# Two transformer blocks on one core: the attention gate's projection made of rounded parts and run before the scores, the pointwise product run behind them

## What was changed

The attention gate's two blocks become four more cut halves. Their three products run right after the convolution gate's blocks, before the queries and keys are turned. The pointwise product, which stood among the softmax's parts, is spread anew: its first 512 columns come right behind the scores, for both tiles, and the last bank behind the turn of tile 1's weights. Keys are now evicted by VectorE; GpSimd cuts more halves and makes `silu_low`. VectorE takes the maxima of tile 0 before it evicts tile 1's scores. Places of several tensors in memory change with it (not shown in full).

```diff
-        OF_Q, OF_LOW, OF_K = 1, 2, 3
-        BY_VEC = 2
+        OF_Q, OF_K = 1, 2
+        BY_VEC, BY_POOL = 2, 23
...
-            for half in cut_halves[BY_VEC:-1]:
+            for half in cut_halves[BY_VEC:BY_POOL] + conv_halves[0:3]:
                 eng.wait_ge(half_high, half.number)
                 eng.tensor_tensor(half.low, half.cut(wide[half.block % NS], half.k),
                                   half.high.bitcast(F32), ALU.subtract).then_inc(pool_low, 1)
+            eng.wait_ge(silu_high_set, 1)
+            eng.tensor_tensor(silu_low[:], acc, silu_high[:].bitcast(F32), ALU.subtract)\
+               .then_inc(silu_low_set, 1)
...
-            for k in range(22):
+            for k in range(26):
...
-            def projected(to):
-                w = wide[pe.slot()]
-                for t in range(T):
-                    tokens(to, w, xT, t)
-                release.append((to.full, to.n))
...
             conv_to_tokens(1)
+            for block in range(12, 14):
+                split_projected(to_act, block, x_parts)
+            wait(ln_ready, 1)
+            to_features(to_act, lambda t: convT[:, t])
             wait(qk_ready, OF_Q)
             to_features(to_vec, lambda t: qk[:, t].rearrange("p m d -> p (m d)"))
             wait(qk_ready, OF_K)
-            to_features(to_act, lambda t: qk[:, T + t].rearrange("p m d -> p (m d)"))
-            wait(qkT_set, 2)
-            scores(0)
+            to_features(to_vec, lambda t: qk[:, T + t].rearrange("p m d -> p (m d)"))
...
-            to_features(to_act, lambda t: convT[:, t], (ln_ready, 1), 8)
+            wait(qkT_set, 1)
+            scores(0)
             scores(1)
             scores_read.left_by = (vec_full, to_vec.n)
-            projected(to_act)
-            projected(to_act)
-            soft_to_keys(0, to_vec)
-            turned0.append((vec_full, to_vec.n))
             wait(silu_low_set, 1)
             conv_product(0, 0)
+            conv_product(1, 0)
+            release.append((vec_full, to_vec.n))
+            soft_to_keys(0, to_vec)
+            conv_product(0, 1)
             values(0)
-            conv_product(0, 1)
             soft_to_keys(1, to_act)
             weights_read.left_by = (act_full, to_act.n)
-            conv_product(1, 0)
+            conv_product(1, 1)
             release.append((vec_full, to_vec.n))
             values(1)
             y_features(0)
-            conv_product(1, 1)
-            release.append((vec_full, to_vec.n))
...
-            for c in range(0, HEADS, 2):
-                b = mine.take()
-                do(cp(qT[:, c:c + 2, :], view(ps[b], 0, (2, S))), vec_free)
-            e.sem_inc(qkT_set, 1)
...
+            for dst in (qT, kT[0]):
+                for c in range(0, HEADS, 2):
+                    b = mine.take()
+                    do(cp(dst[:, c:c + 2, :], view(ps[b], 0, (2, S))), vec_free)
+            e.sem_inc(qkT_set, 1)
+            for t in range(T):
                 for maps in bank_heads(t, MAPS):
...
-            for t in range(T):
                 do(e.tensor_reduce(mx[:, t], tiles[t], AX.X, ALU.max))
...
             weigh(0)
-            vec_half(v, conv_halves[2])
+            conv_part(0, 0)
             vec_half(v, conv_halves[3])
-            keys(0)
+            conv_part(1, 0)
+            keys0()
             v.answer()
             weigh(1)
-            conv_part(0, 0)
             conv_part(0, 1)
+            vec_half(v, out_halves[0])
+            conv_part(1, 1)
             sub_norm(0)
             merged(0)
-            conv_part(1, 0)
-            vec_half(v, out_halves[0])
-            attended(1)
+            vec_half(v, out_halves[1])
             y_features(0)
-            vec_half(v, out_halves[1])
-            sub_norm(1)
-            conv_part(1, 1)
-            merged(1)
             for half in out_halves[2:4]:
                 vec_half(v, half)
+            sub_norm(1)
+            merged(1)
...
+            act_half(a, next(nxt))
+            gates(gate_attn, 0)
+            for half in conv_halves[0:2]:
+                act_half(a, half)
+            gates(gate_attn, 1)
+            a.eng.sem_inc(gate_set, 1)
+            act_half(a, conv_halves[2])
...
             exps(0)
+            act_half(a, conv_halves[3])
             exps(1)
-            wait(*turned0[0])
             for n in range(2):
-                gates(gate_attn, n)
-            a.eng.sem_inc(gate_set, 1)
...
```

More of the change, by code:

```diff
@@ L2204, in hybrid @@
         tap_rows = arena[0:TAPS + 3, qk0 + 2048:qk0 + 2048 + D]
-        tiles = [view(arena, 0, (MAPS, P)), view(arena, qk0, (MAPS, S))]
-        softT = xT[:].rearrange("p c s -> p (c s)").rearrange("p (b q) -> p b q", q=P)
+        x_place = xT[:].rearrange("p c s -> p (c s)")
+        tiles = [x_place.rearrange("p (m q) -> p m q", q=P), view(arena, qk0, (MAPS, S))]
+        softT = [view(arena, qk_T0 + D, (HEADS, P)),
+                 x_place.rearrange("p (b q) -> p b q", q=P)]
         y_attn = view(arena, qk_T0, (T, D))
@@ L2210, in hybrid @@
         gate1 = gainb[0][:]
-        centred = view(arena, qk0, (D,))
+        centred = x_place[:, 0:D]
         scratch = [y_attn[:, 1], gate_conv[:, 0]]
@@ L2215, in hybrid @@
         silu_high_set, silu_low_set = sem("conv_silu_high_set"), sem("conv_silu_low_set")
-        out_places = [parts_at(f"hybrid_out_high{k}", "arena", qk0 + k * HALF, HALF)
-                      for k in range(2)]
+        out_place = parts_at("hybrid_out_high", "arena", qk0, HALF)
         convT = xn
@@ L2240, in hybrid @@
         pool_low = sem("gpsimd_half_low")
-        OF_Q, OF_LOW, OF_K = 1, 2, 3
-        BY_VEC = 2
+        OF_Q, OF_K = 1, 2
+        BY_VEC, BY_POOL = 2, 23
         cut_halves, x_rest, conv_halves, out_halves = [], [], [], []
-        y_full, turned0 = [], []
+        y_full = []
         scores_read, weights_read = Reads(), Reads()
@@ L2316, in pe_part @@
             kT_home = ring_tail[(first + 3) % NS]
-            for k, (place, left) in enumerate(((places[1], cut_halves[19]),
-                                               (places[2], cut_halves[20]),
-                                               (places[0], cut_halves[21]),
+            for k, (place, left) in enumerate(((places[2], cut_halves[23]),
+                                               (places[0], cut_halves[24]),
+                                               (places[1], cut_halves[25]),
                                                (kT_home, scores_read))):
                 conv_halves.append(Half(first + 14 + k // 2, by_rows, k % 2, place, left))
[L2322 to L2325, removed]
+            for k, (place, left) in enumerate(((places[2], conv_halves[0]),
+                                               (places[0], conv_halves[1]),
+                                               (kT_home, conv_halves[3]),
+                                               (out_place, weights_read))):
                 out_halves.append(Half(first + 16 + k // 2, by_rows, k % 2, place, left))
+            conv_low = cut_halves[BY_VEC - 1].number + len(cut_halves) - BY_POOL + 1
             def half_parts(half):
@@ L2331, in half_parts @@
                     return pe_half(pe, half)
-                if half is cut_halves[-1]:
-                    wait(qk_ready, OF_LOW)
+                if k >= BY_POOL:
+                    wait(half_low, cut_halves[BY_VEC - 1].number + k + 1 - BY_POOL)
                     return half.high, half.low
@@ L2374, in split_projected @@
                 release.append((to.full, to.n))
[L2376 to L2381, removed]
             def conv_product(t, n):
@@ L2385, in conv_product @@
                 high, low = [half.high for half in both], [half.low for half in both]
-                wait(half_low, cut_halves[BY_VEC - 1].number + 2 * n + 2)
+                wait(pool_low, BY_POOL - BY_VEC + 2 + n)
+                if n:
+                    wait(half_low, conv_low)
                 b = to_vec.fill()
@@ L2407, in conv_to_tokens, with to_features @@
                     ins.then_inc(act_full, 1)
-            def to_features(to, src, ready=None, busy=0):
+            def to_features(to, src):
                 for c in range(0, DC, 2):
                     b = to.fill()
-                    if c == 0 and ready is not None:
-                        keep_busy(pe, ps[b][:, 0:P], busy)
-                        wait(*ready)
                     for k in range(2):
@@ L2450, in values @@
                         for k in range(t + 1):
-                            ins = mm(ps[b][:, n * P:(n + 1) * P], softT[:, (t + 1) * hd + k, :],
+                            ins = mm(ps[b][:, n * P:(n + 1) * P], softT[t][:, (t + 1) * hd + k, :],
                                      val[:, k, hd * P:(hd + 1) * P], start=k == 0, stop=k == t)
@@ L2467, in out_product @@
                 high, low = [half.high for half in both], [half.low for half in both]
```

(93 more changed lines are left out.)

## The program it belongs to

```python
proj = h @ w_in[l]
ca, cb, q, k, v, gate_conv, gate_attn = jnp.split(proj, offsets, axis=-1)
y_conv = conformer_conv(ca, cb, ...)   # gate, 31 taps, layer norm, silu, @ w_pw2 + b_pw2
y_attn = diff_attention(q, k, v, ...)  # 16 maps of 64: softmax; 8 heads of 128; head norm
merged = jax.nn.sigmoid(gate_conv) * y_conv + jax.nn.sigmoid(gate_attn) * y_attn
x = x + g1 * (merged @ w_out[l])
```

## The kernel as it stood

| what | value |
|---|---|
| time, median of 3 runs | 1519.21 us (1518.9 to 1519.42) |
| the profiled execution's own time | 1515.62 us |
| its span | 1513.9 us |
| granted TensorE clock, mean | 0.998 of full speed |
| TensorE matmul busy | 1477.8 us (98%) |
| VectorE busy | 752.7 us (50%) |
| ScalarE busy | 575.4 us (38%) |
| GpSimd busy | 133.0 us (9%) |

### Profiler output for the unedited kernel

How to read it: one execution, slowest core, us unless ns; L and a number is a source line. 1 busy time by engine, 2 the same in 40 slices (tenths; PEclk the granted TensorE clock), 3 DMA queues, 4 the chain that set the end, 5 groups by cost and what they waited for, 6 DMA issues and landing times.

```text
span 1513.9 us, 28557 instructions
## 1 busy us (share of the span) xinstructions
PE 1477.8 (98%) x10948; PEld 1055.0 (70%) x10948; DVE 752.7 (50%) x1252; ACT 575.4 (38%) x946; POOL 133.0 (9%) x116
## 2 busy tenths in 40 slices
PE   8999999999999999999999989999999999999997
PEld 8999978767598799999797856774444444444442
DVE  5555537464573765554799986772222212121223
ACT  5333353133352543333647596232222222222221
POOL 3200010100000000000278500000000000000000
PEclk9999999999999999999999999999999999999999
DMA  9955475310653395643956413569999987988995
GB/s 326 320 171 175 152 265 178 111 58 1 215 189 136 129 320 189 203 164 135 317 170 215 172 56 113 190 255 395 358 411 412 387 298 291 380 310 335 407 349 211
DMA packets 153774, 358.33 MB, mean 237 GB/s; under 512 B 12639, under 2 KB 59951, under 8 KB 147248
## 3 DMA queue, kind: packets, MB, share of 16 engines
q1 hardware_dynamic: 150704, 352.48, 63.9%
q0 software_dynamic: 1792, 3.09, 0.7%
q10 hardware_dynamic: 1152, 1.07, 0.2%
HBM read 581.99 MB, written 1.11 MB: 385 GB/s over the span
## 4 chain that ended last, share of the span: by engine, by line
PE 87%; DMA 4%; DVE 3%; ACT 3%; SPq 1%; issue 1%; ACTq 0%; DVEq 0%
PE bank L708 15%; PE bank L3303 12%; PE bank L667 8%; PE bank L3331 6%; PE bank L2367 6%; PE bank L1120 5%; PE bank L3232 4%; PE bank L3212 3%; PE bank L1941 3%; PE bank L1958 3%; PE bank L2352 2%; PE bank L1437 2%; PE bank L2379 2%; DMA ring<-in_w_exp_down 2%; PE bank L688 2%; DMA ring<-in_w_exp_gu 2%
## 5 line engine op out<-in xcount | busy, mean ns | idle before, releaser
L781 DVE TENSOR_TENSOR w_low<-ring,w_high 128x2048 fp32r<-128x2048 f32 x60 | 137.4, 2292 | 78.0 <-ACT w_high L746 78.0
L746 ACT ACTIVATE w_high<-ring 128x2048 fp32r<-128x2048 f32 x60 | 114.6, 1913 | 64.3 <-PE bank L667 59.2
L3331 PE MATMUL bank<-ring,arena 128*32 128x512 f32 x768 | 116.5, 593 | 0.4 <-ACT xT L3596 0.2
L3331 PE MATMUL bank<-arena 128*32 128x512 f32 x256 | 115.8, 593 | 0.0
L3303 PE MATMUL bank<-ring,xT 128*32 128x512 f32 x768 | 113.3, 592 | 2.3 <-DMA ring<-in_w_exp_gu 1.5
L3303 PE MATMUL bank<-ring,xn 128*32 128x512 f32 x768 | 112.9, 592 | 2.1 <-DVE xn L3527 1.3
L3533 DVE SCALAR_TENSOR_TENSOR arena<-bank,arena 128x256 f32<-128x256 f32 x32 | 15.5, 483 | 196.4 <-ACT arena L3605 196.4
L3303 PE MATMUL bank<-arena,xT 128*32 128x512 f32 x256 | 113.0, 592 | 0.0
L3303 PE MATMUL bank<-arena,xn 128*32 128x512 f32 x256 | 112.5, 592 | 0.0
L2611 DVE SCALAR_TENSOR_TENSOR bank<-arena,sm,bank 128x256 f32<-128x256 f32 x232 | 91.1, 480 | 0.0
L3605 ACT ACTIVATE arena<-bank 128x256 f32<-128x256 f32 x32 | 12.3, 384 | 206.7 <-PE bank L3303 206.7
(11 more groups left out here) (651 smaller groups left out, 3124.8 us busy)
## 6 DMA issues: line engine op xcount, KB each, us to landing
ring<-in_w_exp_gu SPq DMA_DIRECT2D x256, 512.0 KB
ring<-in_w_exp_gu SPq DMA_DIRECT2D x66, 1024.0 KB, 5.9
ring<-in_w_exp_down SPq DMA_DIRECT2D x128, 512.0 KB
arena<-in_w_exp_gu SPq DMA_DIRECT2D x128, 512.0 KB
ring<-in_w_exp_down SPq DMA_DIRECT2D x33, 1024.0 KB, 9.0
arena<-in_w_exp_down SPq DMA_DIRECT2D x64, 512.0 KB
ring<-in_w_in SPq DMA_DIRECT2D x42, 768.0 KB, 6.1
ring<-in_ffn_w_gate SPq DMA_DIRECT2D x21, 1024.0 KB, 7.0
```

Source lines behind the costliest of these rows:

```text
L746: ac.eng.activation(high[:], raw_piece(s, p), ACT.Copy).then_inc(high_set[p], 1)
L781: v.eng.tensor_tensor(low[:], raw_piece((base + a) % NS, p), high[:].bitcast(F32), ALU.subtract).then_inc(low_set[p], 1)
L3331: ins = mm(ps[6 + n][r, :], hidT[:, j, r], down_of(g, i)[:, j, n * 512:(n + 1) * 512], start=j == 0, stop=j == 1, skip_group_check=True)
```

## A guess before measuring

TensorE was taken to set the pace, hiding softmax; savings of 5.5 and some 6 us alone gave near 1508 us. With softmax's cover lost, the stage ends about 6 us later: likeliest 1524.5 us, between 1514 and 1531.

## Measured

Change in run time: +0.67%.

The changed kernel takes 1527.98 us (median of 4, 1526.58 to 1530.85) against 1519.06 us before, a ratio of 1.0067 with the interval 1.0051 to 1.0083: slower by 0.67%, about 9 to 10 us. The profiled execution took 1526.58 us with a span of 1524.5 us.

The account below looks back on a forecast made before the run.

Parts of the forecast that it names:

- 6 us, plus or minus 5: End of the changed stage: forecast to come about 6 us later than before, plus or minus 5.
- Products of rounded parts, 22.2 us instead of 27.66: Attention gate on TensorE: 64 full-precision matmuls (27.66 us) become 96 of rounded parts at 0.231 us each, saving 5.5.
- Scores at about 904 us: Gate's blocks run from about 873.7 to 896 us; 32 transposes (4 us) and eight VectorE copies bring scores to about 904.
- Thirty-seven us of softmax, laid end to end, from the scores to tile 1's turn: Tile 1's softmax chain takes 37 us against about 28 us of TensorE work; its turn comes near 941.5, not 936.75.
- About 10 us of idle TensorE behind the turn, and the stretch near 45 us: Behind tile 1's turn: TensorE idles about 10 us around tile 0's norm and merge; stretch to output's end stays near 45.
- The strongest way to the other side: Softmax instructions overlap better, TensorE stays fed, about 8 of its 11 us stay, giving 1511 us; chance of faster 0.2.

## Looking back

### Why the prediction was right, and which of its terms were too small

The prediction said slower, 1524.5 us (1514 to 1531); 1527.98 us was measured, against 1519.06 before. The direction and the mechanism held: the gate's products had covered the softmax, and without this cover TensorE waits for VectorE. At the end of the stage, though, it had 6 us, plus or minus 5, and the traces show 11.9. The whole time lies well inside its range because that range is wider, and because the two executions differ by 1.3 us the other way outside the stage.

**The main cause.** The products of the attention gate stood between the scores and the turned softmax weights, where they covered the softmax on VectorE and ScalarE; the change put them ahead of the scores. So the scores start 32.2 us into the stage instead of 6.6, which is 25.6 us later. From there to the turn of tile 1's weights the way shrank by only 18.2 us, from 57.2 to 39.05, because the softmax itself takes that long. The turn comes 71.3 us into the stage instead of 63.9: 7.4 of the 11.9 us. Two runs show that the softmax sets this time. When, in the old kernel, 24 us of the gate's products were simply left out, TensorE waited 14.2 us for tile 0's weights and tile 1's turn came only 4.7 us sooner (some 8, by estimate, had the clock stayed full). When, in the changed kernel, VectorE alone got 4.4 us more to do between the scores and the turn, the turn came 4.0 us later. The rest of the loss, 4.6 us, lies behind the turn (49.1 us instead of 44.6), where the last pointwise bank now stands in front of tile 0's norm and merge. That place costs more than 4.6 us: TensorE has one pointwise bank (6.4 us) less to do in this stretch, since it now runs ahead of the turn, and with the last bank put back the stretch was 1.8 us shorter than in the old kernel.

**Products of rounded parts, 22.2 us instead of 27.66.** Measured 23.07. The 4.6 us saved are real, and so are the 2.5 us of waits and the filler transposes (1.95 us) that vanished ahead of the scores; but the softmax begins later and then runs uncovered, and inside the scores the waits grew from 1.8 to 5.1 us.

**Scores at about 904 us.** Right on the clock of the trace (904.02); measured from the start of the gate's blocks they came 31.3 us later, where 30.3 was forecast.

**Thirty-seven us of softmax, laid end to end, from the scores to tile 1's turn.** Measured 39.05, from the same durations: 2.87 for an eviction, 4.42 for a maximum, 0.60 for an exponential. What the sum left out is small: the last scores of tile 1 came at the low clock and held VectorE up by 0.46 us, and a 128x16 operation took 0.90 instead of 0.17 us beside a GpSimd instruction.

**About 10 us of idle TensorE behind the turn, and the stretch near 45 us.** This step was mis-sized. The waits were there, 5.3 us before the two transposes of the result and 2.1 before the first output product, 7.4 in all; the stretch took 49.1 us. The term that was missing is TensorE's clock. Behind a wait of 4.06 us inside the scores the granted clock was 0.50, the lower of its two levels of 1.2 and 2.4 GHz, from about 912 to 919 us; behind the turn's wait of 2.92 us and those of 2.75 and 2.55 us before the transposes of the result it fell again (0.51 from 944 to 946 us, 0.50 from 960 to 966 and from 974 to 976). With dummy matmuls in the waits the clock stayed full and this stretch took 46.1 us, close to the forecast. So the clock cost 3.0 us there, though over the stage the matmuls at half speed add up to some 8 us: the rest of it, all but about 0.5 us, lay in front of waits for VectorE. The 3.0 us belong to the execution and not to the order: with VectorE's maximum taken twice, and no dummy matmuls, the turn and the last transposes ran at the full clock, and the stretch took 46.2 us. The Trainium skill (TensorE: Matmul & The Clock Gate, Why this matters for your kernels) asks to avoid longer idle gaps between bursts of matmuls, because the clock falls back behind them. This trace agrees, behind the waits of 4.06, 2.92 and 2.75 us.

**What of it was the order alone.** With the last pointwise bank put back behind tile 0's transposes the kernel took 1522.64 us, 5.3 less; the turn came at the same place in the stage, and the stretch behind it took 42.7 us, 6.4 less. What is left is 0.30% (0.18 to 0.42) over the kernel before, so this order alone makes up more than half of the loss in the whole time. It cost VectorE an idle 6.7 us before tile 0's norm. The prediction had seen that VectorE must wait there, and still took the stretch for about as long as before.

**The strongest way to the other side** was that VectorE's and ScalarE's work would overlap better and TensorE stay fed, 1511 us. TensorE's waits in the stage, 16.1 us and 5.8 before, show that it didn't.

**A suspect that is none.** In the chain of waits VectorE's share of the whole span rose from 3% to 14%, above all by the convolution. There VectorE met GpSimd, which now cuts two more halves at that moment. The timeline of the two engines shows it:

```profile
860.67 0.42 DVE L2619 TENSOR_TENSOR arena<-arena,sm 128x256 f32<-128x256 f32 x1
861.12 4.74 DVE L2620 TENSOR_TENSOR arena<-arena,sm 128x256 f32<-128x256 f32 x1
865.89 4.73 DVE L2621 TENSOR_TENSOR arena<-arena,sm 128x256 f32<-128x256 f32 x1
```

```profile
860.83 9.51 POOL L2280 TENSOR_TENSOR ring_low<-ring,ring_tail 128x2048 fp32r<-128x2048 f32 x2 [1.76 <-ACT ring_tail L615]
```

Two operations of 0.42 us took 4.7 us each, until GpSimd was done. The chain follows this delay because TensorE then waited for VectorE, but it waited only 0.24 us. That a chain passes through a line says nothing of how much would be won there; the wait at its end does. No run took the collision away, so that it costs nothing is read from this wait and not shown by an experiment.

**What stays open.** The change also has VectorE take tile 0's maxima before it evicts tile 1's scores. This puts 3.4 us (908.11 to 911.48 in the changed kernel's trace) into tile 1's chain and stands behind TensorE's longest wait, 4.06 us; no run took it out, so its share of the 7.4 us is not known. How much a kernel with rounded products in the old place would take was not tried either: the buffers of the rounded input are overwritten by the queries and keys before the scores.

### What to carry to other kernels

Before moving work off the spot between a producer and a slow chain on other engines, add up that chain: what stands there is worth only its length beyond the chain, which here was some 5 to 8 of 24 us. In the new place the moved work pays its full length, unless a wait was there to fill. And price new waits on TensorE twice, once for the idle time and once for the matmuls behind them, which may run at half speed. Only the second price can be avoided with filler work; it counts only where no other engine is waited for behind it, and here it was some 3 of 12 us.

### What the runs showed of the hardware

- The same kind of wait lowers TensorE's clock in one run and not in another. In the changed kernel the turn behind a wait of 2.92 us took 3.36 us; with only the later order changed it stood behind 3.25 us and took 1.97. A single trace thus shifted by 1.4 us at this place.
- VectorE operations with two inputs in SBUF stood still while a GpSimd tensor_tensor ran: 0.42 us became 4.74 and 4.73, and 0.17 became 0.90, when GpSimd's operation ended at 911.30 us and VectorE's, begun at 910.43, at 911.33. The evictions from PSUM that ran beside GpSimd kept their time (four in 2.87 us). The Trainium skill (SBUF — State Buffer, Who interferes with whom) says that a VectorE instruction with two SBUF inputs contends with a GpSimd instruction that reads SBUF. The trace agrees, with 0.42 us grown to 4.74.
